# The order of a unit's three PSUM sums, and the place of the S5 matrix steps

### Which function is being tuned?

```python
h = x + 0.5 * swiglu(rms_norm(x, g_ffn1), w_ffn1_gu, w_ffn1_down)
u = rms_norm(h, g_mix)
q, k, v, zg, r, us5 = split(u @ w_in)
o    = gla_recurrence(q * dk**-0.5, k, v, log_sigmoid(zg @ w_gla_gate + b) / 16)
o    = rms_norm(o, g_gla_out) * silu(r)
o_s5 = s5_mixer(us5, ...)          # discretised diagonal SSM, GELU, GLU
h = h + concat(o, o_s5) @ w_out
h = h + cross_attend(rms_norm(h, g_cross), mem_k, mem_v, w_cq, w_co)
h = h + 0.5 * swiglu(rms_norm(h, g_ffn2), w_ffn2_gu, w_ffn2_down)
y = rms_norm(h, g_final)
# swiglu(x) = (silu(x @ w_g) * (x @ w_u)) @ w_down
```

### Which lines change?

- In each unit with a next one, VectorE forms S1, S2 and S4 of the next unit in a row, then makes the low part of this unit's S3 (`low_last`), and then forms S3 of the next. `high_sums` waits for the third sum and `high_last` for the fourth.
- Where a group of units begins, the sums come in the order S1, S2, S4, S3; `low_sums` of the first unit of each FFN comes ahead of the wait for the last plain block's product.
- Six of the 24 `matrix_step`s go to the last three blocks of the second down group (two a block), and twelve, one a block, stay in the third group, which had eighteen (three in two blocks). The last six stay in the third down group.

```diff
@@ -1496,7 +1496,7 @@
 
             def high_sums(v):
 
-                e.wait_ge(S("sum_ok"), 4 * v + 4)
+                e.wait_ge(S("sum_ok"), 4 * v + 3)
                 if v >= 2:
                     e.wait_ge(S("pr_done"), 7 * v - 9)
                 e.activation(operands(v, S1, 3, 0), sums124, ACT.Copy).then_inc(S("hi_ok"), 1)
@@ -1504,7 +1504,7 @@
             def high_last(v):
 
                 n = units[v] + 1
-                e.wait_ge(S("sum_ok"), 4 * v + 3)
+                e.wait_ge(S("sum_ok"), 4 * v + 4)
                 if v:
                     e.wait_ge(S("pr_done"), 7 * v)
                 if v in (0, FIRST_FFN2):
@@ -2119,11 +2119,11 @@
 
                 nxt, going = after(v), v not in FIRST_UNIT
                 if nxt:
-                    sum_of(S1, nxt)
+                    for j in (S1, S2, S4):
+                        sum_of(j, nxt)
                 low_last(v)
                 if nxt:
-                    for j in (S2, S3, S4):
-                        sum_of(j, nxt)
+                    sum_of(S3, nxt)
                 else:
                     conv(units[v] + 2)
                 if going:
@@ -2181,7 +2181,7 @@
                         conv(n + 2)
                     if i in (0, 2, 3):
                         if b == KD - 3:
-                            for j in (S1, S2, S3, S4):
+                            for j in (S1, S2, S4, S3):
                                 sum_of(j, v + 1)
                         elif b == KD - 2:
                             low_sums(v + 1)
@@ -2189,6 +2189,9 @@
                         second_half_low()
                     if within and b == 4:
                         within()
+                    elif within and b > 4:
+                        matrix_step(2 * b - 10)
+                        matrix_step(2 * b - 9)
 
             def parameters_turned():
 
@@ -2226,9 +2229,7 @@
             def third_group(i, n, par):
 
                 plain_low(i, n, par, groups[4])
-                matrix_step(3 * i + par)
-                if par:
-                    matrix_step(3 * i + 2)
+                matrix_step(6 + 2 * i + par)
 
             def third_down(i, n, par):
 
@@ -2270,6 +2271,8 @@
             conv(2)
             rms(0)
             for n in range(8):
+                if n == 7:
+                    low_sums(0)
                 e.wait_ge(mm_done, seq(n) + 3)
                 hidden(n // 2, n, n % 2, groups[0])
                 if n != 1:
@@ -2282,15 +2285,13 @@
                         tokens_low(k)
                 elif n < 6:
                     tokens_low(n + 2)
-                elif n == 7:
-                    low_sums(0)
                 plain_low(n // 2, n, n % 2, groups[0])
                 if 0 < n < 5:
                     token_sums(n + 3)
                 if n == 3:
                     parameters_turned()
                 elif n == 6:
-                    for j in (S1, S2, S3, S4):
+                    for j in (S1, S2, S4, S3):
                         sum_of(j, 0)
             seven_group(0)
             seven_group(1, within=s5_turned)
@@ -2686,15 +2687,15 @@
                     rms(3)
                     conv(n + 2)
                     tokens_low(KD - 1, base=KD)
+                if b == 3:
+                    low_sums(FIRST_FFN2)
                 e.wait_ge(mm_done, seq(n) + 3)
                 hidden(i, n, b % 2, g)
                 if b:
                     conv(n + 2)
-                if b == 3:
-                    low_sums(FIRST_FFN2)
                 plain_low(i, n, b % 2, g)
                 if b == 2:
-                    for j in (S1, S2, S3, S4):
+                    for j in (S1, S2, S4, S3):
                         sum_of(j, FIRST_FFN2)
             for i in range(2, 5):
                 seven_group(i)
```

### What does the profiler show before the change?

The page is one execution under the profiler, slowest core; times in us unless marked ns, Lnnn a source line. Parts: engine busy times, 40 slices in busy tenths (PEclk is TensorE's granted clock), DMA queues, the critical chain, the costliest instruction groups (busy, mean ns, idle before and its releaser), DMA issues.

```text
span 1295.0 us, 24300 instructions
## 1 busy us (share of the span) xinstructions
PE 1270.0 (98%) x10275; PEld 1230.6 (95%) x10275; DVE 861.3 (67%) x1056; ACT 527.3 (41%) x797; POOL 350.0 (27%) x409
## 2 busy tenths in 40 slices
PE   7999999999999999999999999999999999999997
PEld 6999999999999999999999997599999999999997
DVE  4987379844789736558565537478895589637952
ACT  6544145521223422565443224246453255414543
POOL 0025623276896202000002100032230133102321
PEclk9999999999999999999999999999999999999998
DMA  6232233263213442125423656322233323223221
GB/s 185 81 89 82 82 98 98 82 131 88 83 55 85 90 91 63 53 66 153 120 83 97 203 204 225 133 82 79 84 96 85 98 82 99 83 83 96 86 62 73
DMA packets 227148, 129.95 MB, mean 100 GB/s; under 512 B 22240, under 2 KB 221392, under 8 KB 227024
## 3 DMA queue, kind: packets, MB, share of 16 engines
q1 hardware_dynamic: 223168, 123.37, 33.4%
q10 hardware_dynamic: 3872, 5.04, 1.1%
HBM read 121.42 MB, written 5.78 MB: 98 GB/s over the span
## 4 chain that ended last, share of the span: by engine, by line
PE 89%; DVE 6%; ACT 2%; issue 2%; DMA 0%; SPq 0%; DVEq 0%; ACTq 0%
PE PS L723 86%; PE PS L1315 1%; DVE wl L1967 1%; DVE xl L2076 1%; DMA AR<-in_x_prompt 0%; PE PS L791 0%; ACT wh L1453 0%; DVE PS L2055 0%; ACT gua L1599 0%; DVE PS L2221 0%; DVE Hs L2376 0%; PE PS L1401 0%; DVE gua L2151 0%; PE PS L1293 0%; PE PS L933 0%
## 5 line engine op out<-in xcount | busy, mean ns | idle before, releaser
L1453 ACT ACTIVATE wh<-raw 128x1024 fp32r<-128x1024 f32 (+1 forms) x128 | 132.2, 1033 | 377.0 <-PE PS L723 376.9
L723 PE MATMUL PS<-yh,wh 128*128 128x288 f32 x960 | 206.1, 296 | 2.5 <-DVE yl L2164 1.6
L723 PE MATMUL PS<-yl,wh 128*128 128x288 f32 x960 | 205.0, 295 | 0.0
L723 PE MATMUL PS<-yh,wl 128*128 128x288 f32 x960 | 205.0, 295 | 0.0
L1967 DVE TENSOR_TENSOR wl<-raw,wh 128x1024 fp32r<-128x1024 f32 (+1 forms) x128 | 160.1, 1251 | 62.6 <-ACT wh L1453 61.3
L723 PE MATMUL PS<-xh,wh 128*128 128x288 f32 x768 | 171.7, 305 | 0.3 <-DVEq L2146 0.2
L723 PE MATMUL PS<-xh,ARr 128*128 128x288 f32 x768 | 169.5, 296 | 0.3
L723 PE MATMUL PS<-xh,wl 128*128 128x288 f32 x768 | 164.9, 297 | 0.0
L723 PE MATMUL PS<-xl,wh 128*128 128x288 f32 x768 | 164.8, 296 | 0.0
L723 PEld LDWEIGHTS PS<-yh,wh 128*128 128x128 f32 x960 | 154.0, 188 | 4.2 <-DVE yl L2164 1.8
L723 PEld LDWEIGHTS PS<-yh,wl 128*128 128x128 f32 x960 | 154.3, 188 | 0.0
(11 more groups left out here) (370 smaller groups left out, 2217.0 us busy)
## 6 DMA issues: line engine op xcount, KB each, us to landing
raw<-in_w_ffn_gu SPq DMA_DIRECT2D x88, 512.0 KB, 3.9
raw<-in_w_ffn_down SPq DMA_DIRECT2D x32, 512.0 KB, 4.0
raw<-in_w_in SPq DMA_DIRECT2D x16, 512.0 KB, 4.1
raw<-in_w_ckv SPq DMA_DIRECT2D x16, 512.0 KB, 3.9
raw<-in_w_ffn_down SPq DMA_DIRECT2D x16, 384.0 KB, 3.4
Hs<-in_cache_mem_k SPq DMA_DIRECT2D x6, 1024.0 KB, 7.0
raw<-in_w_out SPq DMA_DIRECT2D x8, 512.0 KB, 4.0
raw<-in_w_cq SPq DMA_DIRECT2D x8, 512.0 KB, 5.1
```

Source lines behind the costliest of these rows:

```text
L723: return e.matmul(out, lhsT, rhs, start=start, stop=stop, **kw)
L1453: e.activation(wh[:, n % 2, 0:K * P], raw[:, n % 4, 0:K * P], ACT.Copy).then_inc(w_hi, 1)
```

### How long did it take before?

| | before |
|---|---|
| time, median of 3 runs (lowest to highest) | 1295.68 us (1295.6 to 1296.47) |
| time of the profiled execution | 1296.79 us |
| its span | 1295.0 us |
| granted TensorE clock, mean | 0.997 |
| TensorE busy | 1270.0 us, 98% |
| VectorE busy | 861.3 us, 67% |
| ScalarE busy | 527.3 us, 41% |
| GpSimd busy | 350.0 us, 27% |

### What happened to the run time?

The edit cost 2.1% of the run time.

The changed kernel takes 1323.43 us (median of 5 runs, 1322.62 to 1324.33) beside 1295.81 us for the kernel before: a ratio of 1.0211, 95% interval 1.0196 to 1.0226, so it is 27.6 us slower. The profiled execution has a span of 1321.6 us beside 1295.0 us, at a granted clock of 0.998. TensorE is still busy 96% of the span, VectorE 69%.

The account below looks back on a forecast made before the run. The prediction took TensorE, busy 98% of the span, to bound the kernel. From 1295.68 us it took off 3.0 and 1.2 us, about 1291.5 us, and predicted 1291.7 us, range 1289.4 to 1295.4.

Parts of the forecast that it names:

- the steady units show almost no wait, so a new order of sums inside them should bring nothing by itself: Inside the steady units, TensorE hardly waits, so reordering VectorE's sums there was claimed to gain nothing by itself.
- The low sums at the first units: First unit of each FFN: low sums move into VectorE's 2.74 us idle stretch, returning 3.0 of TensorE's 3.4 us waits.
- The end of the third group: Third group's end: with two matrix steps in two blocks instead of three, conversions end earlier, returning 1.2 of 2.4 us.
- the 2.21 us that the prediction read: At the third group's end, VectorE runs almost without a gap and a matrix step takes up to 2.21 us.
- The way to the other side: Late high sums stall first units; GpSimd's slowed tables delay sums of squares: 1298.5 us; slower by over 0.2%, chance 0.09.

### Why was the prediction wrong?

**Main cause.** The change is slower because it brings two of VectorE's operations in each unit, the low part and the sum of S3, under GpSimd's two subtractions, which hold up operations with both inputs in SBUF. They grow from 0.69 and 1.20 us to 1.70 and 2.77 us in the median. VectorE's busy time per unit goes from 10.38 to 12.42 us, which is more than the 11.15 us that TensorE needs per unit. Behind these two operations VectorE releases the buffer into which ScalarE copies a product out of PSUM (the "kept product"), and TensorE waits for that copy: in 19 of 32 units, mostly for 1.45 us, 26.8 us in all, where it was 1.1 us. Delaying GpSimd's two subtractions alone, with the new order kept, brought both operations back to 0.69 us and the kernel from 1323.43 to 1291.18 us. The late release is the other half of the cause: with the releasing operation alone moved ahead of the two, and GpSimd as it was, the kernel took 1294.18 us.

**The step that failed: "the steady units show almost no wait, so a new order of sums inside them should bring nothing by itself."** It read the absence of waits as room. The waits tell how often TensorE was late, not how near VectorE was to making it late: in a unit's period VectorE was idle for 0.77 of 11.15 us. The mean share of 67% hid that, as it averages over the whole span. With the new order of the sums alone the kernel took 1321.88 us; with that order put back alone, 1294.29 us.

**What was in sight.** The timeline of the kernel before already showed the mechanism: the same scaling of 576 elements (line 2107) took 1.58 us in the median and 0.76 us at its shortest, and the long ones ended some 0.6 us after a GpSimd subtraction:

```profile
L2107 DVE TENSOR_TENSOR gua<-gua,R x32: 757/1584/1686, 92.4 to 1241.8; 128x576 f32<-128x576 f32 x32
```

The Trainium skill, page "SBUF — State Buffer", section "Who interferes with whom", says that a VectorE instruction with two SBUF inputs contends with a GpSimd instruction that reads SBUF, and that one with at most one SBUF input, outside the 2-port modes, does not. The traces agree: under a GpSimd subtraction, S3, with both inputs in SBUF, took 2.77 us in the changed kernel and 0.69 us with GpSimd delayed, while the sum S4, which reads PSUM, took 0.69 us under one in the kernel before.

**The low sums at the first units (3.0 of 3.4 us back).** The waits for them did vanish, as forecast. But with the order inside the units put back, a neighbour took a part back: the waits for the kept product in the same units rose from 1.1 to 2.4 us, so 2.1 us were left. With the whole change nothing was left, since VectorE's pace in the units behind set the time. With GpSimd delayed, both waits were gone: 3.4 + 1.1 = 4.5 us, near the 4.7 us by which that kernel ran faster than the kernel before.

**The end of the third group (1.2 of 2.4 us back).** Nothing came back: 1.6 and 0.8 us of waits became 1.3 and 1.3 us. The moved steps did free VectorE: with the order inside the units put back, it was busy 57.2 us between 325 and 400 us, where it was 64.1 us in the kernel before. But by the timeline the last operations there are long beside GpSimd, which builds its tables at that time, and one of the steps left in the third down group now falls under it. (A step was also longer than the 2.21 us that the prediction read: one of the third group's last took 2.45 us before.) The kernel with only the order inside the units put back shows it, VectorE and then GpSimd:

```profile
397.16 4.79 DVE L2222 TENSOR_TENSOR AR<-AR 128x1152 f32<-128x1152 f32 x1
401.88 0.74 DVE L2032 SCALAR_TENSOR_TENSOR h<-PS,h 128x576 f32<-128x576 f32 x1
402.54 0.94 DVE L1967 TENSOR_TENSOR wl<-raw,wh 128x768 fp32r<-128x768 f32 x1
```

```profile
396.71 5.76 POOL L655 TENSOR_SCALAR AR<-AR 64x2048 f32<-64x2048 f32 x1
```

A matrix step that took 1.34 us at this place before takes 4.79 us here and ends at 401.95 us, near the 402.47 us of GpSimd's long operation (GpSimd's spans are rough), and TensorE then waits for the conversion behind it, 0.41 us here and 0.90 us one block later. No run moved GpSimd's tables; that they cause this stall is argued, not shown. What the moved steps are worth without it was not measured.

**The way to the other side.** The prediction saw a slower end only at the first units and in GpSimd's tables, at 1298.5 us. It did not name the steady units, where the loss of some 27 us arose.

### What carries over to other kernels?

Before reordering an engine that is not the bottleneck, compare its busy time with the period of the loop that it serves, in that loop; no waits and 93% busy is no room. Where GpSimd works beside VectorE, note for each VectorE operation whether both its inputs lie in SBUF, and lay GpSimd's work under those that read PSUM: the sign here was a group of like operations whose shortest took half as long as the median. And place the operation that releases another engine ahead of those that may be held up: that alone brought the changed kernel from 1323.43 to 1294.18 us, beside 1295.9 us for the kernel before.

### What did the runs show of the hardware?

An output in PSUM does not spare an operation: S1, with both inputs in SBUF and its output in PSUM, took 0.69 us in the median, but 1.80 us in the first unit of the kernel before, from 76.29 us on, while GpSimd's subtraction for A22 ran from 75.87 to 77.53 us. The delay goes both ways, but unevenly: GpSimd's subtraction of 1024 elements took 2.84 us in the changed kernel, where it started while VectorE's `low_last` ran, and 2.42 us with GpSimd delayed, where it started under an operation that reads PSUM. So it lost 0.4 us (GpSimd's spans are rough) where VectorE's S3 lost 2.1 us.
